# The opening of a two-block forward pass: squares taken earlier, the norm gain turned later, the first chunk before the extra tokens, and eighteen unread products

## The chip, the cores and the metric

The kernel runs on one core of a Trainium2 chip. Times are microseconds (us) of device time. The engines are TensorE (PE in the profile; its weight loads are PEld), VectorE (DVE), ScalarE (ACT), GpSimd (POOL) and SyncE (SP), which here only issues DMA transfers. Each engine runs its own list of instructions in order and meets the others only at semaphores.

## The reference

Two transformer-like blocks are applied to 512 tokens of width 1024, and the first block puts 16 extra ("meta") tokens in front of them. The change touches only the first step of the first block, the normalisation of the 528 rows ahead of the first projections:

```python
meta = jnp.broadcast_to(meta_tokens[None].astype(x.dtype), (b, N_META, x.shape[-1]))
h = jnp.concatenate([meta, x], axis=1)
# rmsnorm(h, norm_mix_g[i]):
y = xf * lax.rsqrt(jnp.mean(xf * xf, axis=-1, keepdims=True) + EPS)
a = (y * g.astype(jnp.float32)).astype(x.dtype)
proj = a @ w_in[i]
```

Everything behind it (indexed attention, gated convolution, feed-forward, and a second block with a recurrence and two kinds of attention) is unchanged: it is a long row of 1024-deep projections with attention between them.

## The kernel before, in words

Activations are kept transposed, as 8 chunks of 128 features by tokens. Each fp32 projection is done as three fp32r products per chunk: weights and activations are split into a high part (WH, XH) and a low part (WL, XL), and TensorE adds up WH·XH, WL·XH and WH·XL. GpSimd splits one panel of weights after another (L556 makes WH, L558 WL) from four slots that SyncE loads (L433). The order on each engine is the order in which its block of the program is written; there is no scheduler.

The opening works as follows, by the lines of the kernel before.

- ScalarE issues the loads of the 16 meta rows (L1086, tile XM) and of the norm gain (L1087, eight rows of the tile VR). SyncE issues x in two halves of 512 features (L421, tile XR, semaphores `x_loaded[0]` and `[1]`), and then four weight panels.
- TensorE turns the meta rows (L702), makes a copy of the identity in PSUM (L703, EYE), turns the gain (L705), and then turns x chunk by chunk, four 128 by 128 products for each k of 8 (L718). Chunks k = 0 to 3 need the first half of x. Chunk k = 6 waits for one copy out of PSUM, and k = 7 for two.
- ScalarE copies the turned gain to VEC (L1091), squares the meta rows with a running sum (L1093), and squares two of the four row blocks of each half of x (L1106). VectorE squares the other two (L1498), behind TM, the meta rows times the gain (L1492), which waits for VEC. ScalarE also copies the turned chunks to H0 (L1097, `residual_rows(k)`).
- When all squares are there, VectorE adds them (L1502), ScalarE takes the root (L1111), VectorE the reciprocal (L1504). The reciprocal roots become diagonal matrices DG (L1506, L1508 on VectorE, L1115 on ScalarE), and TensorE multiplies them by ones, which spreads the meta rows' roots (L715, RSTD_META) and the token rows' roots (L716, RSTD_MIX) over the partitions. `mix_turned` tells VectorE that both are there. The turn of the last chunk, k = 7, is queued behind them.
- VectorE makes the normed meta rows (L1511). ScalarE rounds them to XH (L1119), and VectorE takes the rest to XL (L1521). For each chunk VectorE makes H0 times gain times root (L1517, into one of two PSUM banks, NORMED), ScalarE rounds it to XH (L1101, `high(k)`), and VectorE takes the rest to XL (L1524, semaphore `a_lo`).
- TensorE's first projection (`first_keys(0)`, L615) waits for chunk 0 and the meta rows, `first_keys(1)` for chunk 1, and after that the key panel and two query panels (L617) are interleaved by chunk.

GpSimd starts its first weight split when the sum of the squares is made (`sq_total`).

## Time and profile before

| | before |
|---|---|
| median of 3 runs | 1572.56 us (1570.63 to 1573.15) |
| the profiled execution's own time | 1573.25 us |
| its span in the trace | 1571.5 us |
| TensorE busy | 1551.3 us (99%) |
| VectorE, ScalarE, GpSimd busy | 772.2, 380.3 and 907.2 us |
| TensorE idle before its first instruction | 5.19 us |
| TensorE's first projection product starts at | 17.54 us |

The busy shares are over the whole span. The timeline gives, for a run of like instructions, the start, the time from the first start to the last end, and in brackets how long the engine sat idle before it and what released it. Starts that follow each other closer than one duration mean that instructions overlap in the engine's pipeline, so a step in a sum is the distance from start to start.

### The profile page before, as it was taken

How to read it: one execution, taken by the hardware profiler on the slowest of the kernel's cores; microseconds unless marked ns; L12 is line 12 of the kernel's file. 1: busy time of each engine (PE TensorE's matmuls, PEld its weight loads, DVE VectorE, ACT ScalarE, POOL GpSimd, SP SyncE). 2: the span in 40 equal slices, each digit the busy share in tenths (PEclk: the TensorE clock that was granted, in tenths of full speed). 3: DMA queues.
4: the chain of work that ended last, by engine and by line, in shares of the span. 5: the costliest groups of instructions: out<-in, count | busy, mean ns of one | idle time of the engine just before them, and what ended most of it. 6: DMA issues, size and time to landing. Idle time of an engine off the chain costs nothing.

```text
span 1571.5 us, 23193 instructions
## 1 busy us (share of the span) xinstructions
PE 1551.3 (99%) x7909; PEld 1295.4 (82%) x7909; DVE 772.2 (49%) x1165; ACT 380.3 (24%) x768; POOL 907.2 (58%) x536
## 2 busy tenths in 40 slices
PE   7999999999999999999999999999999999999998
PEld 6779999988888888888888888777877888888887
DVE  4467840233335265642343246879645751552355
ACT  4221120133333012110010013455544320220122
POOL 5646556544445667666666666653444666666653
PEclk9999999999999999999999999999999999999999
DMA  6223233322223423333333323321222333333322
GB/s 210 82 67 94 81 88 88 94 62 60 67 67 87 147 87 101 107 94 94 95 99 100 94 87 105 91 69 53 64 71 67 94 94 107 94 93 97 104 81 94
DMA packets 266708, 142.60 MB, mean 91 GB/s; under 512 B 6445, under 2 KB 263749, under 8 KB 266389
## 3 DMA queue, kind: packets, MB, share of 16 engines
q1 hardware_dynamic: 265285, 139.16, 30.4%
q10 hardware_dynamic: 1360, 2.56, 0.4%
q8 instruction: 44, 0.72, 0.2%
q14 instruction: 19, 0.16, 0.0%
HBM read 137.38 MB, written 4.19 MB: 90 GB/s over the span
## 4 chain that ended last, share of the span: by engine, by line
PE 94%; DVE 3%; ACT 2%; issue 1%; DMA 0%; ACTq 0%; DVEq 0%
PE PS L617 72%; PE PS L615 12%; PE PS L810 1%; PE PS L829 1%; PE PS L919 1%; PE PS L763 1%; PE PS L1010 1%; PE PS L820 1%; DVE XC L1862 0%; PE PS L830 0%; PE PS L886 0%; DVE L L1812 0%; DMA VR<-in_norm_mix_g_dram 0%; PE PS L909 0%; PE PS L928 0%
## 5 line engine op out<-in xcount | busy, mean ns | idle before, releaser
L556 POOL TENSOR_SCALAR WH<-RAW 128x1024 fp32r<-128x1024 f32 (+1 forms) x259 | 282.5, 1091 | 622.0 <-DMA RAW<-in_w_in_dram 263.8
L558 POOL TENSOR_TENSOR WL<-RAW,WH 128x1024 fp32r<-128x1024 f32 (+1 forms) x259 | 622.2, 2402 | 21.6
L617 PE MATMUL PS<-BH,WH 128*128 128x512 f32 x928 | 366.8, 395 | 0.2 <-DVE BL L1777 0.2
L617 PE MATMUL PS<-BL,WH 128*128 128x512 f32 x928 | 361.9, 390 | 0.0
L617 PE MATMUL PS<-BH,WL 128*128 128x512 f32 x928 | 361.6, 390 | 0.0
L617 PEld LDWEIGHTS PS<-BH,WH 128*128 128x128 f32 x928 | 174.5, 188 | 41.0 <-issue 5.0
L617 PE MATMUL PS<-AH,WH 128*128 128x512 f32 x528 | 206.3, 391 | 0.0
L617 PE MATMUL PS<-AL,WH 128*128 128x512 f32 x528 | 205.5, 389 | 0.0
L617 PE MATMUL PS<-AH,WL 128*128 128x512 f32 x528 | 205.5, 389 | 0.0
L617 PEld LDWEIGHTS PS<-BH,WL 128*128 128x128 f32 x928 | 174.6, 188 | 37.0 <-issue 1.7
L617 PEld LDWEIGHTS PS<-BL,WH 128*128 128x128 f32 x928 | 174.5, 188 | 36.6
L617 PE MATMUL PS<-XH,WH 128*128 128x512 f32 x288 | 121.2, 421 | 0.6 <-ACT VEC L1157 0.6
L617 PEld LDWEIGHTS PS<-AH,WH 128*128 128x128 f32 x528 | 99.1, 188 | 21.5 <-issue 1.0
L617 PEld LDWEIGHTS PS<-AL,WH 128*128 128x128 f32 x528 | 99.1, 188 | 20.6
L617 PEld LDWEIGHTS PS<-AH,WL 128*128 128x128 f32 x528 | 99.2, 188 | 20.4
L617 PE MATMUL PS<-XL,WH 128*128 128x512 f32 x288 | 112.9, 392 | 0.0
L617 PE MATMUL PS<-XH,WL 128*128 128x512 f32 x288 | 112.3, 390 | 0.0
L615 PE MATMUL PS<-XH,WH 128*128 128x264 f32 (+2 forms) x528 | 107.3, 284 | 2.6 <-DVE XL L1524 2.6
L615 PE MATMUL PS<-XH,WL 128*128 128x264 f32 (+2 forms) x528 | 106.5, 283 | 0.0
L615 PE MATMUL PS<-XL,WH 128*128 128x264 f32 (+2 forms) x528 | 106.4, 283 | 0.0
L1732 DVE SCALAR_TENSOR_TENSOR H<-PS,H 128x512 f32 x40 | 27.6, 690 | 140.1 <-PE PS L617 140.0
L615 PEld LDWEIGHTS PS<-XH,WH 128*128 128x128 f32 (+1 forms) x528 | 81.3, 187 | 4.0 <-ACT H L1097 2.4
(322 smaller groups left out, 1857.7 us busy)
## 6 DMA issues: line engine op xcount, KB each, us to landing
RAW<-in_w_in_dram SPq DMA_DIRECT2D x89, 512.0 KB, 3.6
RAW<-in_w_ff_up_dram SPq DMA_DIRECT2D x44, 512.0 KB, 3.7
RAW<-in_w_gate_dram SPq DMA_DIRECT2D x22, 512.0 KB, 3.7
RAW<-in_w_up_dram SPq DMA_DIRECT2D x22, 512.0 KB, 3.7
RAW<-in_w_down_dram SPq DMA_DIRECT2D x16, 512.0 KB, 4.2
RAW<-in_w_ff_down_dram SPq DMA_DIRECT2D x16, 512.0 KB, 4.1
RAW<-in_w_out_dram SPq DMA_DIRECT2D x10, 512.0 KB, 4.0
RAW<-in_w_conv_out_dram SPq DMA_DIRECT2D x8, 512.0 KB, 4.1
```

The source lines that it names most:

```text
L556: nc.gpsimd.tensor_scalar(WH[:, slot, 0:kc], RAW[:, slot, 0:kc], 1.0, 1.0, ALU.mult, ALU.mult).then_inc(w_hi, 1)
L558: nc.gpsimd.tensor_tensor(WL[:, slot, 0:kc], RAW[:, slot, 0:kc], WH[:, slot, 0:kc].bitcast(F32), ALU.subtract).then_inc(w_ready, 1)
L615: last = mm(into[0:rows, h, 0:wide], w[:, w_at, k, 0:rows], a[:, k, h * wide:(h + 1) * wide], start=st, stop=sp_)
L617: last = mm(bank_of(name, i)[0:rows], w[:, w_at, k, 0:rows], a[:, k, :], start=st, stop=sp_)
L763: last = mm(dst[:, 0:min(EXT[b], BANK)], lhs, KI[r:r + 64, 0:min(EXT[b], BANK)], start=True, stop=True)
L810: last = mm(PX[:, 0, 0:min(EXT[b], BANK)], QS[:, u % 2], head[:, 0:min(EXT[b], BANK)], start=True, stop=True)
L820: nc.tensor.transpose(PB6[:, t * P:(t + 1) * P], LT[:, u % 2, t * P:(t + 1) * P], ident[:])
L829: mm(PB7[:, 0:P], PT[:, u % 2, t * P:(t + 1) * P], V[:, t, at], start=t == 0, stop=False)
L919: last = mm(SB_SET[n % 2][:, SBO[i] + (j - i) * P:SBO[i] + SBW[i]], tri[:] if j == i else nones[:], SBX[:, n % 2, SBO[j]:SBO[j] + SBW[j]], ...
L1010: last = mm(WO2_BANKS[b], w[:, s, 4 * k + b, :], a[:, M2_KC + k, :], start=k == 0 and n == 0, stop=k == 1 and n == 2)
L1732: stt(out=h, in0=bank_of(name, j), scalar=scale, in1=h, op0=ALU.mult, op1=ALU.add).then_inc(freed["dve"], 1)
```

## The change

`KEPT_BUSY` is a new constant, and `UNREAD` names a part of a PSUM bank whose contents nobody reads before it is written afresh. In the squares of ScalarE and VectorE the work on the gain moves behind the first half of x; `residual_rows(1)` moves behind the root, and `residual_rows(2)` behind the diagonals. The two products that spread the roots change places, and each now counts `mix_turned` on its own. VectorE makes chunk 0 before the normed meta rows, and chunk 1 before their low part; ScalarE rounds chunk 0 before the meta rows. Behind the turn of x TensorE turns the identity 18 times into `UNREAD`.

```diff
--- before.py
+++ after.py
@@ -36,6 +36,7 @@
 IDX_HEADS, IDX_DIM = 8, 64
 TOPK = min(256, N // 4)
 PADS = -TOPK % 8
+KEPT_BUSY = 18
 ROUNDS = (TOPK + PADS) // 8
 IDX_SCALE = (IDX_HEADS ** -0.5) * (IDX_DIM ** -0.5)
 ATT_SCALE = P ** -0.5
@@ -388,6 +389,7 @@
         EYE = PS[:, 3, P + KC:2 * P + KC]
         ROWS_T = [PS[:, b, :] for b in (0, 2, 4, 5, 6, 7, 0, 2)]
         NORMED = [PB6, PB7]
+        UNREAD = PS[:, 4, 0:P]
 
         def cols(ap, w):
 
@@ -701,9 +703,10 @@
             for k in range(KC):
                 nc.tensor.transpose(EARLY[:, k * META:(k + 1) * META], XM[:, k * P:(k + 1) * P], ident[0:META, 0:META])
             nc.tensor.transpose(EYE, ident[:], ident[:])
-            pe.wait_ge(gain_loaded, 16)
-            nc.tensor.transpose(EARLY[:, P:P + KC], VR[V_MIX:V_MIX + KC, 0, :], ident[0:KC, 0:KC]).then_inc(gain_turned, 1)
             for k in range(KC):
+                if k == 2:
+                    pe.wait_ge(gain_loaded, 16)
+                    nc.tensor.transpose(EARLY[:, P:P + KC], VR[V_MIX:V_MIX + KC, 0, :], ident[0:KC, 0:KC]).then_inc(gain_turned, 1)
                 if k % (KC // 2) == 0:
                     pe.wait_ge(x_loaded[k // (KC // 2)], 16)
                 if k >= 6:
@@ -712,11 +715,14 @@
                     pe.wait_ge(gain_ready, 1)
                     pe.wait_ge(dg_act, 2)
                     pe.wait_ge(dg_dve, 3)
-                    mm(RSTD_META, ones[0:META, :], DG[0:META, T:N], start=True, stop=True)
                     mm(RSTD_MIX, ones[:], DG[:, 0:T], start=True, stop=True).then_inc(mix_turned, 1)
+                    mm(RSTD_META, ones[0:META, :], DG[0:META, T:N], start=True, stop=True).then_inc(mix_turned, 1)
                 for t in range(QB):
                     last = nc.tensor.transpose(ROWS_T[k][:, t * P:(t + 1) * P], XR[:, t, k * P:(k + 1) * P], ident[:])
                 last.then_inc(xt_done, 1)
+            pe.wait_ge(h0_ready, 4)
+            for n in range(KEPT_BUSY):
+                nc.tensor.transpose(UNREAD, ident[:], ident[:])
 
             def first_keys(k):
                 panel("ki", 0, 0, a_wide, mix, wide=HALF, rows=IDX_DIM + IDX_HEADS, ks=[k])
@@ -1087,8 +1093,7 @@
             act.dma_start(VR[V_MIX:V_MIX + KC, 0, :], norm_mix_g.rearrange("o (c p) -> (o c) p", p=P)).then_inc(gain_loaded, 16)
             act.wait_ge(const_step, 8)
             go(small[:, 127:128], eps_t[:], ACT.Sqrt)
-            act.wait_ge(gain_turned, 1)
-            go(VEC[:, 0, V_MIX:V_MIX + KC], EARLY[:, P:P + KC], ACT.Copy).then_inc(gain_ready, 1)
+            act.wait_ge(meta_loaded, 16)
             act.wait_ge(sums_cleared, 1)
             go(SQM[:], XM[:], ACT.Square, accum_out=small[0:META, 68:69]).then_inc(sq_act, 1)
 
@@ -1105,19 +1110,20 @@
                 for t in range(2):
                     go(SQX[:, h, t], XR[:, t, h * T:(h + 1) * T], ACT.Square, accum_out=small[:, 64 + 5 * h + t:65 + 5 * h + t]).then_inc(sq_act, 1)
                 if h == 0:
+                    act.wait_ge(gain_turned, 1)
+                    go(VEC[:, 0, V_MIX:V_MIX + KC], EARLY[:, P:P + KC], ACT.Copy).then_inc(gain_ready, 1)
                     residual_rows(0)
-                    residual_rows(1)
             act.wait_ge(sq_total, 1)
             go(small[:, 79:84], small[:, 74:79], ACT.Sqrt, bias=eps_t[:], scale=1.0 / D).then_inc(root_ready, 1)
-            residual_rows(2)
+            residual_rows(1)
             act.wait_ge(rstd_mix, 1)
             for t in range(2, QB):
                 go(DG[:, t * P:(t + 1) * P], ident[:], ACT.Copy, scale=small[:, 84 + t:85 + t]).then_inc(dg_act, 1)
-            for k in range(3, 6):
+            for k in range(2, 6):
                 residual_rows(k)
+            high(0)
             act.wait_ge(meta_normed, 1)
             go(XH[:, :, 0:META], META_NORMED, ACT.Copy).then_inc(meta_hi, 1)
-            high(0)
             residual_rows(6)
             high(1)
             residual_rows(7)
@@ -1488,15 +1494,16 @@
             step(nc.vector.memset(small[:, 64:74], 0.0))
             settled()
             dve.sem_inc(sums_cleared, 1)
-            dve.wait_ge(gain_ready, 1)
-            tt(TM[:], EARLY[:, 0:P].rearrange("p (k m) -> p k m", m=META),
-               VEC[:, 0, V_MIX:V_MIX + KC].unsqueeze(2).to_broadcast([P, KC, META]), ALU.mult).then_inc(meta_gained, 1)
             for h in range(2):
                 dve.wait_ge(x_loaded[h], 16)
                 for t in range(2, QB):
                     x_t = XR[:, t, h * T:(h + 1) * T]
                     stt(out=SQX[:, h, t], in0=x_t, scalar=1.0, in1=x_t, op0=ALU.mult, op1=ALU.mult,
                         accum_out=small[:, 64 + 5 * h + t:65 + 5 * h + t]).then_inc(sq_dve, 1)
+                if h == 0:
+                    dve.wait_ge(gain_ready, 1)
+                    tt(TM[:], EARLY[:, 0:P].rearrange("p (k m) -> p k m", m=META),
+                       VEC[:, 0, V_MIX:V_MIX + KC].unsqueeze(2).to_broadcast([P, KC, META]), ALU.mult).then_inc(meta_gained, 1)
             dve.wait_ge(sq_act, 5)
             dve.wait_ge(sq_dve, 4)
             tt(small[:, 74:79], small[:, 64:69], small[:, 69:74], ALU.add).then_inc(sq_total, 1)
@@ -1507,8 +1514,6 @@
             for t in range(2):
                 ts(DG[:, t * P:(t + 1) * P], EYE, small[:, 84 + t:85 + t], None, ALU.mult).then_inc(dg_dve, 1)
             dve.wait_ge(mix_turned, 1)
-            dve.wait_ge(meta_gained, 1)
-            tt(META_NORMED, TM[:], RSTD_META.unsqueeze(1).to_broadcast([P, KC, META]), ALU.mult).then_inc(meta_normed, 1)
             for k in range(KC + 1):
                 if k < KC:
                     dve.wait_ge(h0_ready, max(k + 1, min(5 + k, 6)))
@@ -1517,9 +1522,13 @@
                     stt(out=NORMED[k % 2], in0=H0[:, k], scalar=VEC[:, 0, V_MIX + k:V_MIX + k + 1], in1=RSTD_MIX,
                         op0=ALU.mult, op1=ALU.mult).then_inc(mix_normed, 1)
                 if k == 0:
+                    dve.wait_ge(mix_turned, 2)
+                    dve.wait_ge(meta_gained, 1)
+                    tt(META_NORMED, TM[:], RSTD_META.unsqueeze(1).to_broadcast([P, KC, META]), ALU.mult).then_inc(meta_normed, 1)
+                elif k == 1:
                     dve.wait_ge(meta_hi, 1)
                     tt(XL[:, :, 0:META], META_NORMED, XH[:, :, 0:META].bitcast(F32), ALU.subtract).then_inc(meta_lo, 1)
-                else:
+                if k >= 1:
                     dve.wait_ge(a_hi, A_USE["mix"] + k)
                     tt(XL[:, k - 1, META:N], NORMED[(k - 1) % 2], XH[:, k - 1, META:N].bitcast(F32), ALU.subtract).then_inc(a_lo, 1)
```

On ScalarE the stretch from the table load to the copies is, before (VEC is the gain, SQM the squares of the meta rows, SQX those of x, H_89 the copied chunks, DG the diagonals, XH the high parts):

```order
L1091 ACTIVATE VEC<-PS 128x8 [waits gain_turned]
L1093 ACTIVATE SQM,small<-XM 16x1024 [waits sums_cleared]
L1106 ACTIVATE SQX,small<-XR 128x512 [waits x_loaded0]
L1106 ACTIVATE SQX,small<-XR 128x512
L1097 ACTIVATE H_89<-PS 128x512 [waits xt_done] x2
L1106 ACTIVATE SQX,small<-XR 128x512 [waits x_loaded1]
L1106 ACTIVATE SQX,small<-XR 128x512
L1111 ACTIVATE small<-small,eps_t 128x5 [waits sq_total]
L1097 ACTIVATE H_89<-PS 128x512 [waits xt_done]
L1115 ACTIVATE DG<-ident,small 128x128 [waits rstd_mix]
L1115 ACTIVATE DG<-ident,small 128x128
L1097 ACTIVATE H_89<-PS 128x512 [waits xt_done] x3
L1119 ACTIVATE XH<-PS 128x8x16 [waits meta_normed]
L1101 ACTIVATE XH<-PS 128x512 [waits mix_normed]
```

and in the changed kernel:

```order
L1098 ACTIVATE SQM,small<-XM 16x1024 [waits sums_cleared,meta_loaded]
L1111 ACTIVATE SQX,small<-XR 128x512 [waits x_loaded0]
L1111 ACTIVATE SQX,small<-XR 128x512
L1114 ACTIVATE VEC<-PS 128x8 [waits gain_turned]
L1102 ACTIVATE H_89<-PS 128x512 [waits xt_done]
L1111 ACTIVATE SQX,small<-XR 128x512 [waits x_loaded1]
L1111 ACTIVATE SQX,small<-XR 128x512
L1117 ACTIVATE small<-small,eps_t 128x5 [waits sq_total]
L1102 ACTIVATE H_89<-PS 128x512 [waits xt_done]
L1121 ACTIVATE DG<-ident,small 128x128 [waits rstd_mix]
L1121 ACTIVATE DG<-ident,small 128x128
L1102 ACTIVATE H_89<-PS 128x512 [waits xt_done] x4
L1106 ACTIVATE XH<-PS 128x512 [waits mix_normed]
L1126 ACTIVATE XH<-PS 128x8x16 [waits meta_normed]
```

The gain's copy moved from the head behind the squares of the first half; one copy instead of two stands ahead of the second half's squares, one is between root and diagonals, and four instead of three stand behind them, and the first 128x512 XH row is now ahead of the meta rows' one.

On VectorE the stretch from the cleared sums to the second chunk's low part is, before (TM is meta rows times gain; the rows into PS are the normed meta rows and the normed chunks):

```order
L1492 TENSOR_TENSOR TM<-PS,VEC 128x128 [waits dve_step,gain_ready]
L1498 SCALAR_TENSOR_TENSOR SQX,small<-XR 128x512 [waits x_loaded0]
L1498 SCALAR_TENSOR_TENSOR SQX,small<-XR 128x512
L1498 SCALAR_TENSOR_TENSOR SQX,small<-XR 128x512 [waits x_loaded1]
L1498 SCALAR_TENSOR_TENSOR SQX,small<-XR 128x512
L1502 TENSOR_TENSOR small<-small 128x5 [waits sq_dve,sq_act]
L1504 RECIPROCAL small<-small 128x5 [waits root_ready]
L1506 TENSOR_SCALAR DG<-PS,small 16x16 [waits rstd_mix]
L1508 TENSOR_SCALAR DG<-PS,small 128x128 x2
L1511 TENSOR_TENSOR PS<-TM,PS 128x128 [waits meta_gained,mix_turned]
L1517 SCALAR_TENSOR_TENSOR PS<-H_89,VEC,PS 128x512 [waits h0_ready]
L1521 TENSOR_TENSOR XL<-PS,XH 128x8x16 [waits meta_hi]
L1517 SCALAR_TENSOR_TENSOR PS<-H_89,VEC,PS 128x512 [waits h0_ready]
L1524 TENSOR_TENSOR XL<-PS,XH 128x512 [waits a_hi]
```

and in the changed kernel:

```order
L1501 SCALAR_TENSOR_TENSOR SQX,small<-XR 128x512 [waits dve_step,x_loaded0]
L1501 SCALAR_TENSOR_TENSOR SQX,small<-XR 128x512
L1505 TENSOR_TENSOR TM<-PS,VEC 128x128 [waits gain_ready]
L1501 SCALAR_TENSOR_TENSOR SQX,small<-XR 128x512 [waits x_loaded1]
L1501 SCALAR_TENSOR_TENSOR SQX,small<-XR 128x512
L1509 TENSOR_TENSOR small<-small 128x5 [waits sq_dve,sq_act]
L1511 RECIPROCAL small<-small 128x5 [waits root_ready]
L1513 TENSOR_SCALAR DG<-PS,small 16x16 [waits rstd_mix]
L1515 TENSOR_SCALAR DG<-PS,small 128x128 x2
L1522 SCALAR_TENSOR_TENSOR PS<-H_89,VEC,PS 128x512 [waits h0_ready,mix_turned]
L1527 TENSOR_TENSOR PS<-TM,PS 128x128 [waits meta_gained,mix_turned]
L1522 SCALAR_TENSOR_TENSOR PS<-H_89,VEC,PS 128x512 [waits h0_ready]
L1530 TENSOR_TENSOR XL<-PS,XH 128x8x16 [waits meta_hi]
L1533 TENSOR_TENSOR XL<-PS,XH 128x512 [waits a_hi]
```

TM moved between the halves' squares, and the normed chunks 0 and 1 each moved ahead of one instruction on the meta rows.

On TensorE the opening up to the first projection is, before (`PS<-ident,VR` turns the gain, `PS<-DG,ones` spreads the roots):

```order
L702 MATMUL PS<-ident,XM 128x16 x7
L703 MATMUL PS<-ident 128x128
L705 MATMUL PS<-ident,VR 128x8 [waits gain_loaded]
L718 MATMUL PS<-ident,XR 128x128 [waits x_loaded0]
L718 MATMUL PS<-ident,XR 128x128 x15
L718 MATMUL PS<-ident,XR 128x128 [waits x_loaded1]
L718 MATMUL PS<-ident,XR 128x128 x7
L718 MATMUL PS<-ident,XR 128x128 [waits h0_ready]
L718 MATMUL PS<-ident,XR 128x128 x3
L715 MATMUL PS<-DG,ones 128x16 [waits dg_act,dg_dve,gain_ready,h0_ready]
L716 MATMUL PS<-DG,ones 128x512
L718 MATMUL PS<-ident,XR 128x128 x4
L615 MATMUL PS<-XH,WH 72x264 [waits freed_act,w_ready,a_lo,meta_lo,h0_ready]
```

and in the changed kernel:

```order
L704 MATMUL PS<-ident,XM 128x16 x7
L705 MATMUL PS<-ident 128x128
L721 MATMUL PS<-ident,XR 128x128 [waits x_loaded0]
L721 MATMUL PS<-ident,XR 128x128 x7
L709 MATMUL PS<-ident,VR 128x8 [waits gain_loaded]
L721 MATMUL PS<-ident,XR 128x128 x8
L721 MATMUL PS<-ident,XR 128x128 [waits x_loaded1]
L721 MATMUL PS<-ident,XR 128x128 x7
L721 MATMUL PS<-ident,XR 128x128 [waits h0_ready]
L721 MATMUL PS<-ident,XR 128x128 x3
L718 MATMUL PS<-DG,ones 128x512 [waits dg_act,dg_dve,gain_ready,h0_ready]
L719 MATMUL PS<-DG,ones 128x16
L721 MATMUL PS<-ident,XR 128x128 x4
L725 MATMUL PS<-ident 128x128 [waits h0_ready]
L725 MATMUL PS<-ident 128x128 x17
L617 MATMUL PS<-XH,WH 72x264 [waits freed_act,w_ready,a_lo,meta_lo,h0_ready]
```

The gain's turn moved behind eight of the turns of x, the 512-wide product with DG is ahead of the 16-wide one, and 18 products of the identity with itself stand ahead of the first projection.

## Rows read from the trace of the kernel before

**Rows 1.** The page, chain that ended last: shares of the span by engine.
```profile
PE 94%; DVE 3%; ACT 2%; issue 1%; DMA 0%; ACTq 0%; DVEq 0%
```

**Rows 2.** Timeline of TensorE: start us, us, engine line op xcount, idle before and releaser.
```profile
5.19 1.00 PE L702 MATMUL PS<-ident,XM 16*128 16x16 f32 x8 [5.19 <-DMA XM<-in_meta_tokens_dram]
6.12 0.47 PE L703 MATMUL PS<-ident 128*128 128x128 f32 x1
6.76 0.27 PE L705 MATMUL PS<-ident,VR 8*128 8x8 f32 x1 [0.17 <-DMA VR<-in_norm_mix_g_dram]
...
13.53 0.36 PE L715 MATMUL PS<-DG,ones 16*128 16x16 f32 x2 [2.08 <-ACT DG L1115]
13.82 1.12 PE L716 MATMUL PS<-DG,ones 128*128 128x512 f32 x2
14.79 0.60 PE L718 MATMUL PS<-ident,XR 128*128 128x128 f32 x4
17.54 0.43 PE L615 MATMUL PS<-XH,WH 128*72 128x264 f32 x2 [2.15 <-DVE XL L1524]
...
18.89 0.46 PE L615 MATMUL PS<-XH,WH 128*72 128x264 f32 x2 [0.43 <-DVE XL L1524]
```

**Rows 3.** Chain that ended last, in order of time: start us, us, what.
```profile
7.07 0.18 ACT VEC L1091
7.25 1.03 ACT SQM L1093 x2
8.28 1.22 ACT SQX L1106 x4
...
10.46 1.23 ACT SQX L1106 x4
```

**Rows 4.** The loads of x and first two weight panels (lines L421, L433), issue to landing.
```profile
DMA to landing us min/median/max: 5.5/6.5/7.5
...
DMA to landing us min/median/max: 8.4/8.9/9.3
```

**Rows 5.** The turns of x (line L718): xcount, duration ns min/median/max, first and last start.
```profile
L718 PE MATMUL PS<-ident,XR x32: 272/273/474, 7.0 to 15.1; 128*128 128x128 f32 x32
```

**Rows 6.** Stretches: us, busy us (xcount) of PE, PEld, DVE, ACT, POOL, PEclk, DMA share, GB/s.
```profile
6.96:9.50 2.54, 2.54 (x13) 2.54 (x13) 2.12 (x6) 2.43 (x8) 0.00 (x0) 1.00 1.09 376
...
1088.00:1091.50 3.50, 3.50 (x12) 2.90 (x12) 3.43 (x4) 0.75 (x4) 0.00 (x0) 0.52 0.00 0
```

**Rows 7.** Timeline of ScalarE.
```profile
12.60 0.68 ACT L1115 ACTIVATE DG<-ident,small 128x128 f32<-128x128 f32 x2
13.18 1.55 ACT L1097 ACTIVATE H<-PS 128x512 f32<-128x512 f32 x3
15.32 0.28 ACT L1119 ACTIVATE XH<-PS 128x128 fp32r<-128x128 f32 x1 [0.58 <-DVE PS L1511]
15.98 0.60 ACT L1101 ACTIVATE XH<-PS 128x512 fp32r<-128x512 f32 x1 [0.38 <-DVE PS L1517]
```

**Rows 8.** Timeline of VectorE.
```profile
14.99 0.30 DVE L1511 TENSOR_TENSOR PS<-TM,PS 128x128 f32<-128x128 f32 x1 [1.78 <-PE PS L716]
15.19 0.75 DVE L1517 SCALAR_TENSOR_TENSOR PS<-H,VEC,PS 128x512 f32<-128x512 f32 x1
15.85 0.28 DVE L1521 TENSOR_TENSOR XL<-PS,XH 128x128 fp32r<-128x128 f32 x1
16.05 0.74 DVE L1517 SCALAR_TENSOR_TENSOR PS<-H,VEC,PS 128x512 f32<-128x512 f32 x1
16.71 0.68 DVE L1524 TENSOR_TENSOR XL<-PS,XH 128x512 fp32r<-128x512 f32 x1
17.49 0.75 DVE L1517 SCALAR_TENSOR_TENSOR PS<-H,VEC,PS 128x512 f32<-128x512 f32 x1
18.16 0.68 DVE L1524 TENSOR_TENSOR XL<-PS,XH 128x512 fp32r<-128x512 f32 x1
```

**Rows 9.** Timeline of GpSimd: the split of the second weight panel.
```profile
16.83 2.38 POOL L558 TENSOR_TENSOR WL<-RAW,WH 128x1024 fp32r<-128x1024 f32 x1
```

## The prediction, made before the changed kernel ran

> **What bounds the kernel now.** I read the chain that ended last first. 94% of the span on it is TensorE [rows 1]. So whatever lets TensorE start its unbroken work earlier, or adds to that work, moves the whole kernel by as much, and other engines' busy time counts only where TensorE waits for it. The change lies in the first 19 us, so I then read TensorE's timeline there. It shows three waits besides the first load: 2.08 us before the roots are spread, 2.15 us before `first_keys(0)` at 17.54, and 0.43 us before `first_keys(1)` at 18.89, the last two for the low part of a chunk (XL) [rows 2]. From 18.89 on no later instruction of the opening lets it wait, so the kernel is paced by the moment at which chunk 1's low part is there. I take 18.89 as the mark and ask when that instruction starts in the changed kernel.
>
> The chain inside the opening says what that hangs on. ScalarE copies the gain at 7.07, and behind it stand the squares of the meta rows, the first half of x, two copies, and from 10.46 the second half [rows 3]. The gain itself came late: TensorE was held by its load until 6.76 [rows 2]. So 1.03 us of meta squares and a wait for a 4 KB load stand ahead of the sum of squares.
>
> **Part 1, the squares and the gain.** TensorE makes its copy of the identity at 6.12 [rows 2]. The first half of x was issued as the first of two loads, and took 5.5 us from about 0.8, so it lands at 6.3. The second took 7.5 us from 1.3, so 8.8 [rows 4]. (Each of these loads is issued unchanged.) The turns of x start slowly: 13 are under way in the 2.54 us from 6.96, so 12 steps of 0.21 us, with durations up to 474 ns, though the column of the granted clock stands at 1.00. In the later turn of chunk 7 four take 0.60 us with 0.27 for the last, so steps of 0.11 [rows 2, 5, 6]. The turns thus start at 6.35 instead of 6.96. Eight of them now stand ahead of the gain, 8 × 0.21 = 1.70, so the gain turns at 8.05. It took 0.31 us from there to ScalarE's copy (6.76 to 7.07), so VEC is at 8.36.
>
> ScalarE meanwhile: the meta squares need only the rows that landed by 5.19, so they run from about 5.3 to 6.3 in what was idle time. The first half's squares take 1.22 us, from 6.35 to 7.6. Then it waits, 0.8 us, for the gain's turn. That is a new wait. From 8.36 come the gain's copy, 0.18, and one copy of a chunk, 0.48 (three take 1.55 with about 0.58 for the last [rows 7]), so the second half's squares start at 9.02 instead of 10.46. Its data landed at 8.8. This is 1.44 us earlier. If that wait were not there, the landing would allow at most 10.46 − 8.9 = 1.6. If the first half landed only at 6.96, the time at which the trace first shows it used, the step would give 0.6 less, 0.85. VectorE's half of this work has TM between its two pairs, after the gain at about 8.6, and its last square ends at some 10.1, just under ScalarE's 10.25, so ScalarE still ends last.
>
> **Part 2, from the sum to the spread roots.** The copy of chunk 1 is now in the place where chunk 2's was, between root and diagonals. Sum, root, reciprocal and diagonals keep their steps, so TensorE is released at 13.53 − 1.46 = 12.07 (rounding 1.44 by the starts in the timeline). The 16-wide products took 13.82 − 13.53 = 0.29 ahead of the wide ones. They now stand behind, so VectorE can have the wide result 14.99 − 13.82 = 1.17 us after the start, at 13.24 [rows 2, 8]. It also waits for five copied chunks. The diagonals start on ScalarE at 12.60 − 1.46 = 11.14, and the copies 0.58 later at 11.72. Chunk 4 is the third of them, so it ends at 11.72 + 0.97 + 0.58 = 13.27 [rows 7]. The two arrive together. Chunk 0 starts at 13.29 and was at 15.19.
>
> **Part 3, chunks and meta rows.** VectorE: chunk 0 at 13.29, meta rows at 13.29 + 0.66 = 13.95, chunk 1 at 14.15 (0.20 for the meta rows, 14.99 to 15.19), free at 14.81. ScalarE rounds chunk 0 at 13.29 + 0.79 = 14.08, the meta rows 0.49 later at 14.57, ready at 14.85. The meta rows' low part starts at 14.88, chunk 0's low part 0.20 later at 15.08. From there to chunk 1's low part it is 18.16 − 16.71 = 1.45 as before, so 16.53, and from this to TensorE 18.89 − 18.16 = 0.73, so **17.26 instead of 18.89: 1.63 us earlier** [rows 7, 8]. The swap of chunk and meta rows itself is worth little: the rest of 0.17 is the 0.29 of the swapped products less ScalarE's later rounding of the meta rows.
>
> **Part 4, the eighteen products.** The turn of chunk 7 stands behind both products, at 12.07 + 0.97 + 0.29 = 13.33, and ends issuing at 13.77. 18 × 0.11 = 2.0 us brings it to 15.77. `first_keys(0)` can start 17.54 − 16.71 = 0.83 behind chunk 0's low part, at 15.91. So the products fit with 0.14 us to spare, and `first_keys(0)` itself has 0.5 us before chunk 1. I cost them at nothing. At steps of 0.21 they would end at 17.6, and `first_keys(1)` would be at about 18.4, which leaves 0.5 us of the gain. That is the other end.
>
> **Part 5, what could now be late.** The query panel after `first_keys(1)` needs the second weight panel split. That ended at 16.83 + 2.38 = 19.21 [rows 9]; GpSimd starts with the sum of squares, so at 19.21 − 1.46 = 17.75. The query panel wants it at 17.26 + 0.8 = 18.06. It holds, with 0.3 us to spare. The first weight panel landed at 1.9 + 8.4 = 10.3 [rows 4], and GpSimd wants it at 10.8. All later waits of the kernel are for work that moves along with TensorE.
>
> **The sum.** −1.6 us. The profiled execution took 1573.25 us (span 1571.5), which would become 1571.65. It lies 0.7 above the median of the runs shown, so from 1572.56 the forecast is **1571.0 us**.
>
> **The rivals.**
> *A, the new wait takes most of it.* ScalarE's wait for the gain stands behind eight turns. If the first half of x is only usable near 6.96, as the trace shows it first used, or if VectorE's TM pushes its last square behind ScalarE's, the first step shrinks to 0.85 and the whole to 1.0 or less. With some tenths for the split panel that is 0.6 to 1.0: 1571.8. For it: the landing times are known from one execution, and the two engines' last squares lie 0.15 apart. Against: a landing of 6.3 by the row.
> *B, slower.* The fillers run at TensorE's low rate, and the first projections behind them too. TensorE ran at the low rate until about 9.5 [rows 6]. If the wait before 12.07 sends it back, the fillers end at 18.0 (chunk 7's turn takes 0.2 more, too), and the twelve products of `first_keys(0)` and `(1)`, 1.5 us at full rate, take 2.9, ending at 20.9 where they ended at 19.7. That is 1.2 us later than before: 1573.8. It decides at the wait between the turns and the spread roots. Against: that wait was 2.08 us before, and is now about 0.7, and behind the 2.08 and the 2.15 the steps were still the short ones [rows 2].
> The Trainium skill, "TensorE: Matmul & The Clock Gate", section "PE-mode transpose", says that products in transpose mode are not counted as activity that raises the clock in the same way, which would speak for B. This trace speaks against it: the turns of x fell from 474 to 272 ns with nothing but turns ahead of them [rows 5].
> *C, a larger gain.* A shift can move a low-clock stretch. The one in the second block, from 1088, has a granted clock of 0.52 over 3.5 us [rows 6]. It comes after a wait, and if with other timing it is not granted, up to 3.5 × 0.48 = 1.7 us come on top: 3.3 us in all, 1569.3.
> *D, it doesn't do what it says:* a gain lost in a later stretch paced by VectorE. Against: such stretches begin only when TensorE has come to them, and so they shift too.
>
> **How the numbers follow.** Forecast (0.8 to 2.4 us gained) 0.66; A with D 0.16; B 0.07; C 0.11. What a measurement of this kernel can tell from no change is about 0.2%, 3.1 us: faster than 1569.4, slower than 1575.7. The forecast, A, and B fall inside. Of C half goes beyond, and of the others 0.02, so faster 0.08. Slower takes something that no case here prices beyond B, 0.03. Same 0.89. The three runs before spread over 2.5 us, which is more than the effect, so the range is that spread about the cases: 1569.2 at C's end to 1573.2, where A and the upper half of the spread are. The forecast alone would have 1569.9 to 1572.2.
>
> **What would show it.** In the changed profile: meta squares near 5.3; a wait of ScalarE of some 0.8 us before its copy of the gain; TensorE released for the roots near 12.1; the 18 products with steps of 0.11, ending before 16; `first_keys(1)` near 17.3, and no wait on GpSimd behind it. It is wrong if the second half's squares start after 9.6, if the products' durations are over 400 ns, or if `first_keys(1)` is early and the span is not.

## The result, and the profile after

| | before | after |
|---|---|---|
| median | 1573.15 us (1569.31 to 1578.14, 11 runs) | 1568.69 us (1568.35 to 1569.09, 11 runs) |
| ratio | | 0.997, interval 0.996 to 0.998 |
| profiled execution's own time | 1573.25 us | 1568.94 us |
| span | 1571.5 us | 1566.9 us |

The change gained 4.5 us, 0.3%, where 1.6 us were forecast. 1568.69 lies outside the range of 1569.2 to 1573.2, and "faster by over 0.2%", which had a chance of 0.08, is what happened. The kernel before also spreads over 8.8 us in its executions and the kernel after over 0.7 us (2.6 us when it ran again): the change took away most of a spread as well as part of a mean.

The chain that ended last, after. It is TensorE even more than it was [rows 1].

```profile
PE 96%; DVE 2%; ACT 1%; issue 0%; DMA 0%; ACTq 0%; DVEq 0%
```

TensorE's timeline after (start us, us, engine, line, operation, count, idle before and its releaser):

```profile
5.34 1.00 PE L704 MATMUL PS<-ident,XM 16*128 16x16 f32 x8 [5.34 <-DMA XM<-in_meta_tokens_dram]
6.28 0.47 PE L705 MATMUL PS<-ident 128*128 128x128 f32 x1
6.55 1.92 PE L721 MATMUL PS<-ident,XR 128*128 128x128 f32 x8
8.39 0.27 PE L709 MATMUL PS<-ident,VR 8*128 8x8 f32 x1
8.59 3.27 PE L721 MATMUL PS<-ident,XR 128*128 128x128 f32 x20
12.46 1.10 PE L718 MATMUL PS<-DG,ones 128*128 128x512 f32 x2 [0.60 <-ACT DG L1121]
...
14.30 2.13 PE L725 MATMUL PS<-ident 128*128 128x128 f32 x18
16.37 0.43 PE L617 MATMUL PS<-XH,WH 128*72 128x264 f32 x2
...
17.73 0.47 PE L617 MATMUL PS<-XH,WH 128*72 128x264 f32 x2 [0.44 <-DVE XL L1533]
```

ScalarE's timeline after:

```profile
5.37 1.06 ACT L1098 ACTIVATE SQM<-XM 16x1024 f32<-16x1024 f32 x1 [1.74 <-DVEq L1496]
...
8.70 0.18 ACT L1114 ACTIVATE VEC<-PS 128x8 f32<-128x8 f32 x1 [0.92 <-PE PS L709]
...
9.25 0.63 ACT L1111 ACTIVATE SQX<-XR 128x512 f32<-128x512 f32 x1
...
12.08 2.04 ACT L1102 ACTIVATE H<-PS 128x512 f32<-128x512 f32 x4
```

VectorE's, where chunk 0 begins:

```profile
13.75 0.76 DVE L1522 SCALAR_TENSOR_TENSOR PS<-H,VEC,PS 128x512 f32<-128x512 f32 x1 [1.64 <-ACT H L1102]
```

The order of the opening came out as forecast: the meta squares stand at 5.37, ScalarE waits 0.92 us for the gain, and the last wait is again for a chunk's low part. `first_keys(1)` started at 17.73 instead of 18.89, 1.16 us earlier. The 18 products end at 16.43, just as `first_keys(0)` is released. So 3.4 of the 4.6 us between the two profiles are not in the opening.

**Where they are.** The matmuls behind the opening have the same order in both kernels, so I counted them from the end and set each beside its partner. Mark A is the 2649th from the last, mark B the 2100th, mark C the last one.

| | opening to A | A to B | B to C | C at |
|---|---|---|---|---|
| before | 987.21 | 117.29 | 461.36 | 1565.86 |
| after | 985.53 | 114.37 | 461.37 | 1561.27 |
| gained | 1.68 | 2.92 | −0.01 | 4.59 |

From 18 to 960 us the distance of the two kernels is constant, 1.13 us (1.12 to 1.16). At 984.58 the kernel before has a wait of 0.21 us that the kernel after lacks, and it leaves some 0.5 us with what is around it. Then 2.92 us come between 987 and 1104, where the change touches no line. The rows by stretch say the same: stretch, then busy us (count) of PE, PEld, DVE, ACT, POOL, granted clock, DMA share, GB/s. Before:

```profile
19.00:950.00 931.00, 930.38 (x5047) 794.48 (x5048) 407.36 (x660) 167.80 (x394) 545.88 (x309) 1.00 0.32 91
950.00:1050.00 100.00, 99.79 (x435) 77.99 (x434) 72.64 (x89) 44.70 (x66) 63.94 (x37) 1.00 0.31 91
1050.00:1110.00 60.00, 56.30 (x310) 43.60 (x310) 55.06 (x85) 36.05 (x119) 24.59 (x14) 0.97 0.19 56
```

After:

```profile
19.00:950.00 931.00, 930.38 (x5045) 794.52 (x5044) 396.05 (x660) 167.78 (x395) 544.64 (x309) 1.00 0.32 91
950.00:1050.00 100.00, 100.00 (x438) 78.46 (x437) 72.45 (x88) 45.74 (x71) 65.41 (x38) 1.00 0.31 90
1050.00:1110.00 60.00, 57.88 (x335) 45.15 (x334) 56.95 (x85) 37.50 (x123) 25.22 (x15) 1.00 0.21 60
```

In the same 60 us TensorE does 335 products instead of 310, and its granted clock is 1.00 instead of 0.97.

**What happens there.** This is the attention of the second block, in which TensorE turns the weights L that VectorE scales (line L1831 before, L1840 after). TensorE's waits for it, total, times, longest, are in the kernel before:

```profile
PE PS L957 <- DVE L L1831: 3.6, 4, 2.3
```

and in the kernel after:

```profile
PE PS L963 <- DVE L L1840: 2.0, 4, 0.5
```

The longest, with what stands around it, before:

```profile
1075.39 2.68 POOL L558 TENSOR_TENSOR WL<-RAW,WH 128x1024 fp32r<-128x1024 f32 x1
1075.77 3.38 DVE L1862 TENSOR_TENSOR_SCAN XC<-RP,IP 128x512 f32<-128x512 f32 x1
...
1083.32 2.35 POOL L558 TENSOR_TENSOR WL<-RAW,WH 128x1024 fp32r<-128x1024 f32 x1
1083.33 2.48 DVE L1831 SCALAR_TENSOR_TENSOR L<-L,small 128x128 f32<-128x128 f32 x1
1085.87 0.33 PE L957 MATMUL PS<-ident,L 128*128 128x128 f32 x1 [2.26 <-DVE L L1831]
1086.23 0.35 DVE L1831 SCALAR_TENSOR_TENSOR L<-L,small 128x128 f32<-128x128 f32 x1
```

And after:

```profile
1071.86 2.40 POOL L560 TENSOR_TENSOR WL<-RAW,WH 128x1024 fp32r<-128x1024 f32 x1
1072.09 2.72 DVE L1840 SCALAR_TENSOR_TENSOR L<-L,small 128x512 f32<-128x512 f32 x1
1075.23 0.75 DVE L1840 SCALAR_TENSOR_TENSOR L<-L,small 128x512 f32<-128x512 f32 x1
1075.90 1.22 DVE L1871 TENSOR_TENSOR_SCAN XC<-RP,IP 128x512 f32<-128x512 f32 x1
...
1081.28 0.35 DVE L1840 SCALAR_TENSOR_TENSOR L<-L,small 128x128 f32<-128x128 f32 x1
1081.92 1.05 POOL L558 TENSOR_SCALAR WH<-RAW 128x1024 fp32r<-128x1024 f32 x1 [7.66 <-DMA RAW<-in_w_in_dram]
1083.06 2.37 POOL L560 TENSOR_TENSOR WL<-RAW,WH 128x1024 fp32r<-128x1024 f32 x1
```

The VectorE instruction that takes 0.35 us at 1086.23 takes 2.48 us at 1083.33, and ends 0.14 us behind the GpSimd split that began 0.01 us before it. The scan that takes 1.22 us takes 3.38 beside another split, which began 0.38 us ahead of it. In these rows VectorE is held while GpSimd's two-input split runs. The Trainium skill, "SBUF — State Buffer", section "Terms", calls this the shared port pair, an exclusive lock that is held for the full instruction; by that rule, the trace agrees. So the small instruction loses 2.1 us if it starts with a split, and nothing if it comes well before (1081.28 in the kernel after). In the kernel after, another instruction is held instead, the 2.72 us at 1072.09, and it costs TensorE 0.48 us. Behind the 2.26 us of idle time the kernel before then has its low-clock stretch at 1088 [rows 6], which the kernel after lacks. Followed from product to product, the distance goes from 1.68 us at mark A to 3.2 when the waits are over, to 4.8 when the low clock is, and to 4.6 at mark B. So about 1.5 us are the waits and 1.6 the clock.

The two holds of the kernel before hang together. The split at 1075.39 holds the scan for 2.16 us. The scaling at 1083.33 and the split beside it both start 5.2 us behind the end of that first split (1078.07). In the kernel after the first split comes ahead of the scan, and the scaling (1081.28) is 1.8 us ahead of the next split (1083.06).

### The profile page after: what moved, and what is told of

The parts are those of the page before. It is cut to its first block, busy times and chain, and to the rows that moved or that the text cites. A ratio compares the mean times of both kernels' runs of the same rounds, so it can differ in the third digit from the quotient of the medians.

```text
span 1566.9 us, 23231 instructions
## 1 busy us (share of the span) xinstructions
PE 1552.1 (99%) x7927; PEld 1296.7 (83%) x7927; DVE 758.9 (48%) x1165; ACT 379.7 (24%) x768; POOL 905.8 (58%) x536
## 4 chain that ended last, share of the span: by engine, by line
PE 96%; DVE 2%; ACT 1%; issue 0%; DMA 0%; ACTq 0%; DVEq 0%
PE PS L619 75%; PE PS L617 12%; PE PS L816 1%; PE PS L835 1%; PE PS L925 1%; PE PS L769 1%; PE PS L1016 1%; PE PS L826 1%; PE PS L836 0%; PE PS L892 0%; PE PS L970 0%; PE PS L915 0%; DVE L L1821 0%; PE PS L934 0%; DMA XM<-in_meta_tokens_dram 0%
## 5 line engine op out<-in xcount | busy, mean ns | idle before, releaser
L558 POOL TENSOR_SCALAR WH<-RAW 128x1024 fp32r<-128x1024 f32 (+1 forms) x259 | 278.9, 1077 | 618.7 <-DMA RAW<-in_w_in_dram 264.3
```

Of the source, the lines that this page charges most:

```text
L558: nc.gpsimd.tensor_scalar(WH[:, slot, 0:kc], RAW[:, slot, 0:kc], 1.0, 1.0, ALU.mult, ALU.mult).then_inc(w_hi, 1)
```

## The experiments

Thirteen new kernels ran, and each of the two kernels once more. `fill18` and `pad_end` are built on the kernel before and have its order, the others are built on the kernel after and have the new one. All that follows leans on this table, so it stands first. "Low clock near 19" is a stretch of some 3.4 us at a granted clock near 0.5 within 16.8 to 22.6 us of the profiled execution; A to B is as above, for the profiled execution; below 115 us I call it the short form, above 115 the long form. (For `pad_end` the marks are counted without its added products.) The other columns are of all executions, so the last three say which form one of them had. Ratios are to runs of the kernel before beside them.

| kernel | median (range) us | ratio to before, interval | low clock near 19 | A at | A to B |
|---|---|---|---|---|---|
| before again | 1572.2 (1570.9 to 1578.9) | 1.000 (0.9989 to 1.0011) | yes | 989.0 | 118.3 |
| fill18 | 1570.1 (1569.5 to 1570.5) | 0.998 (0.9970 to 0.9989) | no | 986.9 | 114.6 |
| pad_end | 1573.4 (1571.7 to 1577.6) | 1.0005 (0.9996 to 1.0014) | yes | 988.2 | 114.0 |
| k0 | 1572.9 (1569.8 to 1574.6) | 0.9996 (0.9985 to 1.0006) | yes | 988.3 | 116.8 |
| k0_pool | 1571.8 (1570.0 to 1575.2) | 1.000 (0.9991 to 1.0009) | yes | 987.2 | 114.0 |
| k0_scratch | 1571.5 (1568.8 to 1577.0) | 0.9998 (0.9986 to 1.0009) | no | 985.7 | 118.5 |
| k0_input | 1570.9 (1569.3 to 1575.1) | 0.9987 (0.9975 to 0.9999) | yes | 987.5 | 114.0 |
| wide2 | 1572.5 (1568.4 to 1573.6) | 0.9999 (0.9990 to 1.0007) | no | 985.7 | 117.2 |
| wide2_pool | 1571.5 (1568.7 to 1572.1) | 0.9989 (0.9980 to 0.9998) | no | 985.7 | 115.9 |
| k8 | 1569.5 (1568.4 to 1572.0) | 0.9975 (0.9965 to 0.9985) | no | 986.0 | 117.3 |
| onecol | 1569.9 (1568.9 to 1571.9) | 0.9983 (0.9974 to 0.9991) | yes | 986.8 | 113.9 |
| k33 | 1570.3 (1570.2 to 1571.2) | 0.9982 (0.9972 to 0.9992) | no | 987.4 | 114.4 |
| after again | 1569.0 (1568.3 to 1570.9) | 0.9977 (0.9968 to 0.9987) | no | 985.7 | 114.1 |
| after_input | 1568.7 (1568.2 to 1569.3) | 0.9968 (0.9957 to 0.9979) | no | 985.6 | 114.0 |
| gainlate | 1568.7 (1568.2 to 1571.8) | 0.9978 (0.9969 to 0.9986) | no | 985.5 | 114.2 |

### The two parts apart

The first four kernels take the change apart. `before_again` is the kernel before, unchanged.

> The kernel before, unchanged, for a second trace and the spread of its runs. Known so far: the opening of the changed kernel gives 1.13 us (first_keys(1) at 17.73 instead of 18.89) and this offset stays constant up to 960 us; the other 3.4 us of the 4.6 us between the two traces arise from 960 to 1110, where VectorE instructions were drawn out while GpSimd split weights. Theory PHASE (the traced execution of before met GpSimd's splits unluckily in 1050 to 1110, and how they meet varies from execution to execution): another trace of the same kernel has its first projection at 17.5 again but another length of the stretch 960 to 1110, and the runs spread over 5 us or more. Theory CLOCK (TensorE falls to its low clock behind the opening's idle times in some executions): the stretch 20 to 50 us differs by 1 us or more between the slow and the quick executions, and 960 to 1110 does not.

`k0` has the new order without the 18 products.

```diff
-KEPT_BUSY = 18
+KEPT_BUSY = 0
```

> The changed kernel without its 18 unread products, all else of the change kept. PHASE: first_keys(1) stays at 17.7, because the products ended where first_keys(0) could start anyway; time equals the changed kernel's 1568.7 or, if the phase against the splits is drawn anew, anything from 1568.5 to 1575 with a wide spread. CLOCK: median 1.5 us or more above 1568.7 with a spread of several us, as before had, and the changed kernel's narrow spread (0.7 us) is gone, since it is the products that keep the clock up.

`fill18` has the old order, and the products between the turn of chunk 7 and `first_keys(0)`.

```diff
+            pe.wait_ge(h0_ready, 4)
+            for n in range(18):
+                nc.tensor.transpose(UNREAD, ident[:], ident[:])
```

> The kernel before with only the 18 unread products added behind the turn of x (they fill 15.4 to 17.4, where TensorE waited). PHASE: first_keys(0) at 17.54 and first_keys(1) at 18.89 as before, the median and the wide spread of before (1573, 5 us or more). CLOCK: the spread shrinks to 1 us and the median is 1569.8, the changed kernel's 1568.7 plus the 1.13 us of the opening.

`k33` has 33 of them in place of 18.

```diff
-KEPT_BUSY = 18
+KEPT_BUSY = 33
```

> The changed kernel with 33 unread products instead of 18: 15 x 0.11 = 1.65 us more, of which 0.5 us fall into TensorE's wait for chunk 1, so first_keys(1) starts at 18.8 to 18.9 as in the kernel before, with the rest of the change kept. PHASE without a fixed cause in the opening: 1.13 us more than the changed kernel, 1569.8, with a spread drawn anew. CLOCK: 1569.8 with a spread of 1 us. A third theory, START (what counts is how early the first projections start against loads and splits that are tied to nothing in TensorE): the time goes back to 1573.

The products alone (`fill18`) gained 2.5 us in the median, and their spread is 1.0 us. The order alone (`k0`) gained nothing that shows. Its profiled execution can't say why, since its meta rows landed 1.0 us later than in the kernel after, and so it reached `first_keys(1)` no earlier than the kernel before:

```profile
6.35 1.00 PE L704 MATMUL PS<-ident,XM 16*128 16x16 f32 x8 [6.35 <-DMA XM<-in_meta_tokens_dram]
...
18.84 0.47 PE L617 MATMUL PS<-XH,WH 128*72 128x264 f32 x2 [0.45 <-DVE XL L1533]
```

The three other kernels with the new order and no products (`k0_pool`, `k0_scratch`, `k0_input`) did reach it early, at 17.78 to 17.87, and their medians don't show that gain either, or hardly (ratios 1.000, 0.9998, 0.9987). What the four traces have in common with those of the old order is that a low-clock stretch can follow, as in three of the four. The kernel before can have it too. Rows of `before_again`, same columns as the stretches above:

```profile
18.00:19.00 1.00, 0.56 (x6) 0.30 (x4) 0.90 (x2) 0.69 (x2) 1.00 (x1) 1.00 0.06 1
19.00:20.00 1.00, 1.00 (x5) 1.00 (x6) 1.00 (x2) 0.21 (x1) 1.00 (x2) 0.52 0.11 18
20.00:21.00 1.00, 1.00 (x5) 0.90 (x4) 0.90 (x2) 0.39 (x1) 0.92 (x2) 0.50 0.10 18
```

Of the kernel after:

```profile
18.00:20.00 2.00, 2.00 (x13) 1.69 (x12) 1.90 (x4) 0.60 (x1) 1.92 (x3) 1.00 0.08 9
20.00:22.00 2.00, 2.00 (x16) 1.82 (x15) 1.90 (x3) 1.13 (x2) 2.00 (x2) 1.00 0.12 23
```

Five products in a microsecond at the lower level, 1.2 GHz, against six to eight at 2.4 GHz. The stretch put `before_again` 1.55 us further behind the kernel after, from 1.22 to 2.77 us, and the six traces that have it lost 1.1 to 1.55 us in it. The profiled execution of before, on which the prediction was built, was one without it. TensorE's waits alone don't tell the two apart: in `before_again` it waited 0.78 us for the roots, 2.15 for `first_keys(0)` and 0.43 for `first_keys(1)`, in before 2.08, 2.15 and 0.43. The first wait was shorter because 28 turns of x took 5.79 us instead of 4.49: the first record of a granted clock of 1.00 stands at 12.2 us in `before_again` and at 9.5 in before.

33 products are too many: `k33` has a median 1.6 us above that of the kernel after. In its profile the opening accounts for 0.92 us of that; the rest came at 985, with a wait of 0.68 us of the kind that the kernel before has there.

### What in the products does it

`wide2` replaces the 18 products by two wide ones, which end 0.22 us before `first_keys(0)` is released.

```diff
-            for n in range(KEPT_BUSY):
-                nc.tensor.transpose(UNREAD, ident[:], ident[:])
+            for n in range(2):
+                mm(PS[:, 4, :], ones[:], DG[:, 0:T], start=True, stop=True)
```

> The changed kernel with its 18 unread products replaced by two unread 512-wide fp32 products (ones by DG), which fill 1.7 us of the same 2.1 us with far fewer instructions. CLOCK: as the changed kernel, 1568.7 with a spread of 1 us, and loads of w_down at 3.4. LAYOUT: no low clock after 19 us, but loads at 4.1, the stretch 960 to 1110 as long as in the kernel before, and a median of 1570.5 to 1572.

`onecol` keeps 18 instructions and lets each turn one column, from one row only.

```diff
-                nc.tensor.transpose(UNREAD, ident[:], ident[:])
+                nc.tensor.transpose(PS[:, 4, 0:1], ident[0:1, :], ident[0:1, 0:1])
```

> The changed kernel with its 18 unread products cut to one column each: the same number of TensorE instructions in the same place, with hardly any array work. Theory TWO CAUSES (array work in the gap keeps the clock, worth up to 1.6 us in some executions; the number of instructions sets how long the loads of w_down, w_ff_down and w_out take, 3.4 or 4.1 us, and with it 3.4 us in 960 to 1110): loads at 3.4, no low clock at 1088, median 1568.7 to 1570 with some executions 1.6 us longer by a low clock after 19. Theory CLOCK alone: median and spread as without the products (k0: 1572.9, 1569.8 to 1574.6).

`k8` has eight full products.

```diff
-KEPT_BUSY = 18
+KEPT_BUSY = 8
```

> The changed kernel with 8 unread products instead of 18. Opening as changed (first_keys(1) at 17.7). FETCH: the fetch of TensorE's instructions near 1067 comes about 1.8 us earlier against the work than in k0 and 1.9 us later than in the changed kernel, that is some 1.8 us behind the issue of the weight load, inside it. The load lands late, or just in time, and the stretch of about 18.7 us around 1090 is 18.7 only if it lands within 4.2 us. PLACE: the loads of w_down take either 3.4 (then 18.7) or 4.1 (then 21.8 or more), whatever the fetch does. The clock: between k0 and the changed kernel, a low clock in some executions. Median 1569 to 1572.

`pad_end` is the kernel before with 18 one-column products behind TensorE's last turn, waiting for VectorE's last result. Each of them is two instructions in the profile, so 36 are added. Nothing in front of them is moved.

```diff
+            pe.wait_ge(out_ready, 1)
+            for n in range(18):
+                mm(PS[:, 4, 0:1], ident[:], ones[:, 0:1], start=True, stop=True)
```

> The kernel before with 18 one-column products added to TensorE's program behind its last turn, where TensorE is done and the kernel waits for stores; the opening is as before. It lengthens TensorE's program by as many instructions as the 18 unread products do, without filling the opening's idle time. Theory LAYOUT (the longer program places what the kernel loads from memory, or its instructions, otherwise: the loads of w_down, w_ff_down and w_out took 4.0 to 4.2 us in the three traces without the products and 3.4 to 3.5 in the three with them, and so VectorE meets the splits luckily around 1080): these loads take 3.4 us, no low clock at 1088, median below 1571.5; a low clock after 19 may still come. Theory CLOCK (the products act only by keeping TensorE's clock, and the load times follow from it): loads at 4.1, median and spread as before (1572.6, 5 us or more).

There are two effects, and these kernels part them. The low clock near 19 is absent in every trace with full-width products in the gap (18, 33, 8 or 2 wide: nine traces). It is there in `onecol`, with as many instructions and little in them:

```profile
17.00:18.00 1.00, 0.86 (x4) 0.46 (x4) 0.90 (x3) 0.60 (x1) 1.00 (x1) 0.50 0.10 25
18.00:19.00 1.00, 1.00 (x6) 1.00 (x6) 1.00 (x2) 0.38 (x1) 1.00 (x2) 0.50 0.06 1
```

In the traces without full-width work it is there in six of eight. So it is the array's work that goes with a clock that stays up, and not the count of instructions. The later part, A to B, goes the other way: `onecol` has the short form, 113.9, while `wide2` and `k8` have the long one. And `pad_end`, whose only difference lies behind the last product, has it short as well, 114.0. Its last turns show it:

```profile
1560.80 2.93 PE L1063 MATMUL PS<-ident,HG 128*128 128x128 f32 x25
1563.57 4.08 PE L1080 MATMUL PS<-ones,ident 128*128 128x1 f32 x36
```

In the kernel before the same turns start at:

```profile
1563.21 2.93 PE L1063 MATMUL PS<-ident,HG 128*128 128x128 f32 x25
```

TensorE was done with them 2.41 us earlier, although this execution had the low clock near 19. Its median does not show it: 1573.4, where below 1571.5 was expected. The padding itself adds time at the end (from the last turn's start to the end of the span it is 7.3 us, in the kernel before 5.6), but less these 1.7 us the median is still only 0.8 below that of before beside it. So it is open how many of its executions have the short form.

### What decides the later part

`after_again` is the kernel after, unchanged. `gainlate` puts ScalarE's copy of chunk 0 ahead of the gain's, and VectorE's TM behind its sum of squares, to shift the opening by some tenths.

> The changed kernel, unchanged, on this chip beside the others. If its quick stretch 1050 to 1110 was luck of one trace, the second trace shows VectorE held for 2 us at about 1083 and a low clock behind it; if it is fixed, the span is 1566.6 to 1567.4 again and the loads of w_down take 3.4 us.

```diff
@@ ScalarE
+                    residual_rows(0)
                     act.wait_ge(gain_turned, 1)
...
-                    residual_rows(0)
@@ VectorE
-                if h == 0:
-                    dve.wait_ge(gain_ready, 1)
-                    tt(TM[:], ...
...
+            dve.wait_ge(gain_ready, 1)
+            tt(TM[:], ...
```

> The changed kernel with ScalarE's first chunk copy ahead of the gain's copy, and VectorE's product of meta rows and gain behind the sum of squares. The new wait of ScalarE for the turned gain (0.92 us) then hides the copy (0.48), bounded by the landing of the second half of x at 8.85: the second half's squares start at 8.87 instead of 9.25, first_keys(1) at 17.35 instead of 17.73, the median at 1568.3. If the copy is hidden anyway or VectorE becomes the last at the sum, the same 1568.7.

`gainlate` ran 0.24 to 0.27 us ahead of the kernel after as far as 963 us (0.38 were expected), and 0.07 at mark A, and kept the short form. In the median nothing shows.

The next two add 36 small instructions to GpSimd's opening, to `k0` and to `wide2`.

```diff
+            for n in range(36):
+                pool.memset(QT[:, 0, n:n + 1], 0.0)
```

> The changed kernel without the 18 products, and with 36 memsets of one column on GpSimd, in its idle time between 4.2 and 11 us, on a tile that is written afresh later. LAYOUT by the program's whole size: the loads take 3.4 us and the median is 1569 to 1570.5, with a low clock after 19 in some executions. LAYOUT by TensorE's program alone, or CLOCK: loads at 4.1, median 1572.9 as k0.

> The changed kernel with two unread 512-wide products instead of the 18 (as wide2, 1572.5) and the same 36 memsets on GpSimd. If both causes are needed and the program's whole size is what counts: loads at 3.4, no low clock at 19 or 1088, 1568.7 with a spread of 1 us. If only TensorE's own program counts: 1572.5 with loads at 4.1.

Three change what lies in memory: a scratch tensor larger by 256 KB (`k0_scratch`), and an unused input of 384 KB, without the products (`k0_input`) and with them (`after_input`).

```diff
-        h_scratch = nc.dram_tensor("h_scratch", (P, KC, T), F32).ap()
+        h_scratch = nc.dram_tensor("h_scratch", (P, KC + 1, T), F32).ap()[:, 0:KC, :]
```

> The changed kernel without the 18 products, with the memory buffer for H0 made 256 KB larger (the part in use is the same). If the place of the data in memory is what the products changed, and the buffer is placed ahead of the weights, the load times of w_down change: 3.4 and 1570, or another value. If the buffer stands apart from the weights or only instructions count: 4.1 and 1572.9.

```diff
+    arrays["in_unused_dram"] = np.zeros((96, 1024), np.float32)
+    nc.dram_tensor("in_unused_dram", (96, 1024), F32, kind="ExternalInput")
```

> The changed kernel without the 18 products, with one more input of 384 KB, declared ahead of all others and never read. TensorE's instructions are k0's. PLACE: the loads of w_down change from 4.1 to about 3.4. FETCH: they stay at 4.1, and the fetch falls into the load issued at about 1068.5 as in k0; median 1572.

> The changed kernel with the same unread input. PLACE: loads of w_down at 4.1 or another value than 3.4, the gain of 1050 to 1110 in part gone, 1570 to 1572. FETCH: 3.4, no fetch inside the load issued at 1067, and 1568.7.

What these found is a transfer. A split starts when its weight panel has landed. The panel of the split that meets the scan is the one issued at 1067 to 1070. It took, from issue to landing, in the kernel before:

```profile
RAW<-in_w_in_dram SPq DMA_DIRECT2D x1, 512.0 KB, 5.4
```

in the kernel after:

```profile
RAW<-in_w_in_dram SPq DMA_DIRECT2D x1, 512.0 KB, 3.6
```

and in `k0_input`, which has the short form without any product:

```profile
RAW<-in_w_in_dram SPq DMA_DIRECT2D x1, 512.0 KB, 4.0
```

In the raw records of the transfers, the last packet comes 4.9 to 5.1 us behind the issue in all seven traces with A to B above 115, and 3.1 to 3.9 us in the ten with it at 114.6 or below. In those seven, a packet of 16 KB of TensorE's own instructions starts 3.0 to 3.4 us behind the issue, inside the load. (A trace has 44 or 45 packets of this size on a queue of their own, one for every 110 to 140 products in unbroken work. That they are TensorE's instructions is inferred from that.) In nine of the ten it starts elsewhere: before the load's data, nowhere near it (`k33`) or, in `k0_pool` and `k0_input`, 3.5 us behind the issue with the load just done. The tenth is `pad_end`: its packet starts 2.85 us behind the issue, inside the load, and the load still ends at 3.4.

The same records show how the load becomes late. In all seven, 17 to 23 of its 1040 packets are left at 3.3 us, none of these moves while the 16 KB packet does (0.95 us), the first starts 0.01 to 0.02 us before that packet ends, and they follow one by one. A load of another weight near 1284 us is late in the same way in six of the ten short traces, at 4.7 to 5.2 us, and costs nothing there. But a packet at that place does not always do it: 25 other loads of w_in in these traces, with nothing else in flight and such a packet 3.0 to 3.4 us behind their issue, landed at 3.3 to 3.9 us. Which of the 16 DMA engines carries a packet is not in these records.

The loads of some weights differ in another respect too, wherever they are issued. Before and after:

```profile
RAW<-in_w_down_dram SPq DMA_DIRECT2D x16, 512.0 KB, 4.2
```

```profile
RAW<-in_w_down_dram SPq DMA_DIRECT2D x16, 512.0 KB, 3.4
```

The loads of w_in, the late panel among them, are not of this kind: their median is 3.5 to 3.7 us in all 17 traces. Those of w_down take 3.3 to 3.4 us in the eight traces of kernels whose TensorE program is longer by 18 instructions or more, wherever these stand (`pad_end`, `fill18`, `onecol`, `k33`, `gainlate` and the three of after), and 4.0 to 4.2 in the nine others; the loads of w_ff_down, w_conv_out and w_attn_out go with them. Larger scratch, an extra input and a longer GpSimd program did not change that. Slow loads cost nothing by themselves: `k0_pool` and `k0_input` have them, and the short form.

So what is shown is a chain. In all seven long traces the panel is late, its split begins 0.38 us ahead of the scan and holds it (3.4 us for 1.2), and VectorE's next scaling of L and the next split both begin 5.2 to 5.3 us behind the end of the first. That they meet is therefore no accident of these executions: both run from the same moment, GpSimd by way of the next load (issued 0.3 us behind it, landed in 3.6 to 3.7) and VectorE by way of the scan (which ends 1.08 us behind it). In six of the seven that scaling is held for 2.5 us; in `k0` it begins 0.06 us ahead of the split and is free, and the one behind it is held. TensorE's wait is 2.0 to 2.3 us, and in six of the seven a low-clock stretch follows. (In `k0_scratch` the scaling begins 0.05 us ahead of the split and is held all the same.) In all ten short traces the split comes earlier and meets a scaling of L in front of the scan (2.4 to 2.8 us for 0.75), the scan takes 1.2, and TensorE's longest wait there is 0.5 to 1.0 us.

What stays open is what decides whether the panel is late. It waited behind an instruction packet in all seven, but no run moved that packet and nothing else. The length of TensorE's program goes with the time of some loads in all 17 traces, and those are other loads. Nor is the place of data quite excluded for this panel: `k0_scratch` kept the long form and `after_input` is the kernel after to 0.1 us, but `k0_input` and `k0_pool` were short where `k0` was long. These four have the same TensorE program, so one kernel may well have both forms from execution to execution. No kernel was seen in both: before was long twice, after short twice.

Within a kernel the times alone speak for two forms. `k8` has a median of 1569.5 and was profiled in a long execution of 1572.0, and its twelve fall into 1568.4 to 1570.8 and 1571.7 to 1572.0. `wide2_pool` fell in two groups, 1568.7 to 1570.4 and 1571.5 to 1572.1; its profile is the top of the lower one, long and without the low clock. That these groups are the forms is not shown. A third place of this kind lies behind B, near 1212 us, where `before_again`, `k0_pool`, `wide2` and `after_again` have a wait of 0.5 to 1.0 us that the other traces lack; it was not followed up.

## Why the prediction was wrong, point by point

**Part 1, the squares and the gain.** The mechanism was right and the size a little off: second half's squares at 9.25 against 9.02, before 10.46. TensorE started on the meta rows 0.15 us later, because they landed later in this execution, and the first half of x let the turns start at 6.55 and not at 6.35. From there to the gain's copy it took 2.15 us where 2.01 were forecast. The new wait was 0.92 us against 0.8. Together 0.34 us of the forecast had gone by VEC, and the step from there to the second half's squares was 0.11 shorter than forecast (0.55 for 0.66).

**Part 2, the roots.** TensorE was released at 12.46 against 12.07, 1.07 earlier than before instead of 1.46. The tie that I saw between the spread root and the fifth copied chunk went to the copy: VectorE's chunk 0 waited for ScalarE until 13.75 (forecast 13.29). From the second half's squares to the release it took 3.21 us, forecast 3.05.

**Part 3.** From chunk 0 to `first_keys(1)` it took 3.98 us (13.75 to 17.73), forecast 3.97. Each of its terms had a row of before, and none of the waits in it changed hands.

**Part 4, the eighteen products.** Their length was right: 2.13 us for 18, and they end with `first_keys(0)`'s release. Their worth was the first step that failed. "I cost them at nothing" is true only beside the one profiled execution, in which the clock did not fall behind the two waits. I argued from that execution that it does not fall there ("behind the 2.08 and the 2.15 the steps were still the short ones"), and took it for a trait of the kernel. In `before_again` the clock fell at 19.0, with waits that were no longer. The products are worth 2.5 us of the median (`fill18`), the largest single part of the gain. How that divides between the clock near 19, which took 1.1 to 1.55 us where it fell, and the later form, which took 3, the runs don't say, since it needs the share of executions that have each.

**Rival B** had a mechanism that exists, in the wrong kernel and behind the wrong wait. It had the clock fall at the wait for the roots in the new opening; that wait was 0.60 us and the products behind it had steps of 0.12. The clock falls at 16.8 to 19.2, in some executions, with the old order (`before_again`, `pad_end`) and with the new one without full-width products (`k0`); it did not fall there in any trace with 18 full-width products. B also took the low rate until 9.5 from a row whose column shows 1.00 [rows 6]; the steps of 0.21 us show the low rate, and the trace's records of the granted clock begin only at 9.5. The Trainium skill, "TensorE: Matmul & The Clock Gate", section "PE-mode transpose", was weighed for B. By that section products in transpose mode would not count as activity for the clock in the same way, so 18 of them should leave the clock as free to fall as an idle gap. In seven traces with 8, 18 or 33 of them at full width it did not fall near 19, and in six of the eight without full-width work it did, among them `onecol`, whose 18 turns have one column each. Measurement decides: with full-width turns the clock stayed up here.

**Part 5, the rest of the kernel.** "All later waits of the kernel are for work that moves along with TensorE" was the second step that failed. GpSimd's splits move with the landing of their panels, and that landing moved 1.7 us against TensorE. The wait of 2.3 us in the list of waits, and the scaling that took 2.48 us where its like takes 0.35, both stood in the trace of before. I read the low clock behind them (rival C) and not the collision in front. C came nearest with 1569.3. It had the place right, and 1.7 us from the clock, where 1.6 were measured; it lacked the waits in front, which made it 2.9. That a shift of the opening would change this place was not derivable from C: it goes by the landing of one panel, and why that moved is in part open. So C's nearness in the number is in part luck.

None of the three signs that the prediction named for being wrong came: the second half's squares started at 9.25, the products were short, and the span was early with `first_keys(1)`. All three look at the opening or for too small a gain; none looked for a gain that was too large.

**The range.** It was drawn about three runs that spread over 2.5 us. Eleven to thirty-five runs of the same kernel spread over 6.5 to 8.8. The median of before itself stood above its best executions by 2.2 to 3.8 us, which two parts with two forms each would explain, and the change took away most of that. The range had no case in which the change acts on the spread.

**The sum as it stands:** in the two profiles 1.13 us from the opening's order, 0.5 at 984, 2.9 at 987 to 1104, together 4.6 of span. In the medians 2.5 from the products and 1.1 to 1.4 from the order on top of them (1570.11 to 1569.04 and 1568.69, which did not run beside each other), where the opening gave 1.13.

## What to carry to other kernels

Before a cost of nothing is given to an edit, look for the slow forms that other executions of the same kernel may have; a spread of the runs of several microseconds says that they exist, and one profile shows only one of them. Where an instruction takes many times what its like takes, find which instruction of another engine ends just ahead of its end: such a meeting can be gained or lost by a shift, and it is worth a rival of its own. Ask what both instructions run from, since two that wait for the same moment will meet each time. Array work put into a gap that lies ahead of dense work can be worth more than the gap; here full-width work did it, and one-column work left the clock free to fall.

## What the runs showed of the hardware that was not expected

- In the kernel before the granted clock fell to 0.5 for 3.4 us in one profile, behind waits of 0.78, 2.15 and 0.43 us, and stayed at 1.00 in the other, behind 2.08, 2.15 and 0.43.
- With 18 one-column turns in the gap it fell (one trace); with 18 or 33 of 128 columns, eight of them, or two wide products it stayed up in all nine.
- A scaling or a scan of VectorE that started with a GpSimd split, or up to 0.4 us behind its start, was held until the split ended: 0.35 us became 2.48, and 1.22 became 3.38.
- The last 17 to 23 packets of a 512 KB load stood still for 0.95 us while a packet of 16 KB, by inference TensorE's instructions, was moved, and the load landed at 5.3 to 5.5 us for 3.6.
- Eighteen instructions more in TensorE's program, or 36 behind its last useful one, went with 512 KB loads of some weights (w_down and others, not w_in) of 3.4 us instead of 4.1, in 17 of 17 traces. Why is open.
